# Expert outputs kept once in full fp32, split between two engines by halves of the width

**Profile.** How to read it: one execution, slowest core, us unless ns; L and a number is a source line. 1 busy time by engine, 2 the same in 40 slices (tenths; PEclk the granted TensorE clock), 3 DMA queues, 4 the chain that set the end, 5 groups by cost and what they waited for, 6 DMA issues and landing times.

```text
span 1543.7 us, 16049 instructions
## 1 busy us (share of the span) xinstructions
PE 1316.2 (85%) x6668; PEld 736.8 (48%) x6668; DVE 400.2 (26%) x1041; ACT 218.4 (14%) x487; POOL 32.2 (2%) x81
## 2 busy tenths in 40 slices
PE   6999899999999999898997895666799988877554
PEld 5885645444454453555746551221357655522111
DVE  1871411111212111224623321000145423310002
ACT  3030200010100101213402200000123212100001
POOL 0000000000000000002000000000020000000000
PEclk9999999999999999998998898887998998987877
DMA  8943599999999999963022479999970132799994
GB/s 269 396 190 137 217 411 421 420 421 421 421 421 421 421 421 419 382 237 110 1 82 82 158 304 421 421 421 421 398 283 1 35 129 72 319 421 421 421 422 198
DMA packets 89351, 462.64 MB, mean 300 GB/s; under 512 B 13578, under 2 KB 15804, under 8 KB 39612
## 3 DMA queue, kind: packets, MB, share of 16 engines
q1 hardware_dynamic: 88988, 460.52, 74.4%
q10 hardware_dynamic: 288, 1.05, 0.2%
HBM read 460.49 MB, written 1.05 MB: 299 GB/s over the span
## 4 chain that ended last, share of the span: by engine, by line
PE 40%; issue 32%; DMA 17%; DVE 5%; ACT 3%; SPq 3%; POOL 0%; ACTq 0%; POOLq 0%; DVEq 0%
PE psum L607 36%; DMA weight_ring<-w_gate 5%; DMA weight_ring<-w_down 3%; DMA weight_ring<-w_up 3%; SPq L543 3%; DMA moe_spare_slot<-w_up 2%; PE psum L1750 2%; DMA moe_spare_slot<-w_down 2%; DMA memory_keys_values<-w_down 2%; ACT columns L737 1%; PE psum L687 1%; DVE squares L1988 0%; DVE columns L745 0%; PE psum L1868 0%; ACTq L1594 0%
## 5 line engine op out<-in xcount | busy, mean ns | idle before, releaser
L607 PE MATMUL psum<-weight_ring,moe_slots 128*32 128x512 f32 (+1 forms) x1728 | 312.1, 649 | 55.0 <-DMA weight_ring<-w_gate 30.1
L607 PEld LDWEIGHTS psum<-weight_ring,moe_slots 128*32 128x32 f32 (+1 forms) x1728 | 92.2, 131 | 238.8 <-issue 233.7
L607 PE MATMUL psum<-weight_ring,moe_hiddenT 128*64 128x512 f32 (+1 forms) x768 | 165.9, 719 | 45.9 <-DMA weight_ring<-w_down 37.8
L607 PE MATMUL psum<-weight_ring,columns 128*128 128x512 f32 (+3 forms) x464 | 165.6, 517 | 6.2 <-ACT columns L737 2.8
L607 PE MATMUL psum<-columns,weight_ring 128*128 128x256 f32 x576 | 126.1, 380 | 7.0 <-ACT columns L737 7.0
L607 PEld LDWEIGHTS psum<-weight_ring,columns 128*128 128x128 f32 x464 | 84.0, 190 | 83.4 <-issue 70.1
L607 PEld LDWEIGHTS psum<-columns,weight_ring 128*128 128x128 f32 x576 | 109.0, 190 | 22.7 <-ACT columns L737 8.2
L607 PEld LDWEIGHTS psum<-weight_ring,moe_hiddenT 128*64 128x64 f32 (+1 forms) x768 | 53.3, 141 | 137.7 <-issue 137.5
L1437 ACT ACTIVATE moe_out_high<-psum,moe_slot_weight 128x512 fp32r<-128x512 f32 x48 | 30.3, 683 | 562.1 <-PE psum L607 562.1
L1394 DVE SCALAR_TENSOR_TENSOR moe_out_low<-psum,moe_slot_weight,moe_out_high 128x512 fp32r<-128x512 f32 x48 | 33.8, 746 | 254.9 <-ACT moe_out_high L1437 254.9
L607 PE MATMUL psum<-moe_pick,normed_rows 128*128 128x128 f32 x768 | 94.9, 284 | 4.6 <-DVE moe_pick L1370 4.6
(11 more groups left out here) (275 smaller groups left out, 1353.0 us busy)
## 6 DMA issues: line engine op xcount, KB each, us to landing
weight_ring<-w SPq DMA_DIRECT2D x156, 1024.0 KB, 19.8
weight_ring<-w_up SPq DMA_DIRECT2D x59, 1024.0 KB, 19.3
weight_ring<-w_gate SPq DMA_DIRECT2D x53, 1024.0 KB, 26.1
weight_ring<-w_down SPq DMA_DIRECT2D x44, 1024.0 KB, 26.9
weight_ring<-w_in SPq DMA_DIRECT2D x18, 1024.0 KB, 13.0
columns<-w SPq DMA_DIRECT2D x9, 1024.0 KB, 17.8
squares<-w SPq DMA_DIRECT2D x9, 1024.0 KB, 19.9
memory_keys_values<-w SPq DMA_DIRECT2D x9, 1024.0 KB, 19.4
```

The source lines that it names most:

```text
L607: return c.pe.matmul(o, lhsT, rhs, start=start, stop=stop)
```

**Starting point.**

| | before |
|---|---|
| time, median of 3 (lowest to highest) | 1545.2 us (1536.55 to 1551.66) |
| the profiled execution: time, span | 1544.98 us, 1543.7 us |
| PE, DVE, ACT busy | 1316.2, 400.2, 218.4 us |
| 250 to 650 us (first mixture): PE busy, granted clock, DMA share | 393.10 of 400 us, 0.99, 1.02 |
| 1521 to 1543.7 us (end): PE busy, granted clock, DMA share | 10.03 of 22.7 us, 0.65, 0.19 |

**Computes.**

```python
def expert_choice_moe(h, w_router, w_gate, w_up, w_down):
    ...
    gate, idx = lax.top_k(jnp.swapaxes(affinity, 1, 2), cap)
    x_in = jax.vmap(lambda hb, ib: hb[ib])(h, idx)
    a = jnp.einsum('becd,edf->becf', x_in, w_gate)
    u = jnp.einsum('becd,edf->becf', x_in, w_up)
    y = jnp.einsum('becf,efd->becd', jax.nn.silu(a) * u, w_down)
    y = y * gate[..., None].astype(y.dtype)
    return jax.vmap(lambda ib, yb: jnp.zeros((S, D), yb.dtype).at[ib.reshape(-1)].add(yb.reshape(-1, D)))(idx, y)
```

**Change tried.** The output of down is kept once, in fp32, scaled by the slot's weight. Down now does, within each load of the batch, the first 512 columns of all its experts and then the second 512. The first half has a signal of its own; ACT keeps it while PE works on the second, which DVE keeps. Scatter does the first half for both blocks of tokens, and then the second, each as one fp32 matmul in place of two in fp32r. The residual's additions go by halves too.

```diff
-    s.pickT = sb(f"{tag}_pickT", [P, 2, T], stack, F32R)
+    s.pickT = sb(f"{tag}_pickT", [P, 2, T], stack)
...
-    s.y_high = sb(f"{tag}_out_high", [P, D], stack, F32R)
-    s.y_low = sb(f"{tag}_out_low", [P, D], stack, F32R)
+    s.y = sb(f"{tag}_out", [P, D], stack)
...
+def tensor_down(c, s, q):
+
+    batch = side_by_side(q, s.per)
+    for load in range(2):
+        rows = [tensor_load(c, c.weights.first("down", s.m, e, load)) for e in batch]
         for half in range(2):
-            last = mm(c, c.psum[r, DOWN[half], :], s.hiddenT[:, f, r], w[:, half * 512:(half + 1) * 512],
-                      f == 0, f == KF - 1)
-        return last
-
-    return product
+            cs = slice(half * 512, (half + 1) * 512)
+            for j in range(len(rows[0])):
+                for e, (k, w) in zip(batch, [r[j] for r in rows]):
+                    r, f = rows_of(s, e), load * len(rows[0]) + k
+                    last = mm(c, c.psum[r, DOWN[half], :], s.hiddenT[:, f, r], w[:, cs], f == 0, f == KF - 1)
+                    if half == 1 and j == len(rows[0]) - 1:
+                        last.then_inc(c.used, 1)
+            if half == 0 and load == 1:
+                last.then_inc(*c.first_half.next(s.m, q))
...
 def tensor_scatter(c, s, q):
-    for t in range(TT):
-        pT = s.pickT[:, q % 2, t * P:(t + 1) * P]
-        for half in range(2):
-            o, cs = c.psum[:, OUT[2 * t + half], :], slice(half * 512, (half + 1) * 512)
-            mm(c, o, pT, s.y_high[:, cs], q == 0, False)
-            last = mm(c, o, pT, s.y_low[:, cs], False, q == s.n - 1)
-    last.then_inc(*c.scattered.next(s.m, q))
+    for half in range(2):
+        c.pe.wait_ge(*(c.out_in_v if half else c.out_in_a).of(s.m, q))
+        for t in range(TT):
+            last = mm(c, c.psum[:, OUT[2 * t + half], :], s.pickT[:, q % 2, t * P:(t + 1) * P],
+                      s.y[:, half * 512:(half + 1) * 512], q == 0, q == s.n - 1)
+        last.then_inc(*c.scattered.next(s.m, q, half))
...
 def vector_experts(c, s):
...
-            for half in range(2):
-                cs = slice(half * 512, (half + 1) * 512)
-                vec.wait_ge(*c.out_high.of(m, q - 2, half))
-                vec.scalar_tensor_tensor(out=s.y_low[:, cs], in0=c.psum[:, DOWN[half], :],
-                                         scalar=s.slot_w[:, q % 2, 0:1], in1=s.y_high[:, cs].bitcast(F32),
-                                         op0=ALU.mult, op1=ALU.subtract).then_inc(*c.out_low.next(m, q - 2, half))
+            vec.wait_ge(*half_done(c, s, "down", q - 2))
+            vec.wait_ge(*c.pick_kept.of(m, q - 2))
+            if q >= 3:
+                vec.wait_ge(*c.scattered.of(m, q - 3, 1))
+            vec.tensor_scalar(s.y[:, 512:], c.psum[:, DOWN[1], :], s.slot_w[:, q % 2, 0:1], None,
+                              ALU.mult).then_inc(*c.out_in_v.next(m, q - 2))
...
-    vec.wait_ge(*c.scattered.of(m, n - 1))
-    for t in range(TT):
-        for half in range(2):
-            cs = slice(half * 512, (half + 1) * 512)
+    for half in range(2):
+        vec.wait_ge(*c.scattered.of(m, n - 1, half))
+        cs = slice(half * 512, (half + 1) * 512)
+        for t in range(TT):
             last = vec.tensor_tensor(c.x[:, t, cs], c.x[:, t, cs], c.psum[:, OUT[2 * t + half], :], ALU.add)
-        last.then_inc(*c.x_added.next("moe", m, t))
+            if half == 1:
+                last.then_inc(*c.x_added.next("moe", m, t))
...
 def scalar_experts(c, s):
...
-            act.wait_ge(*half_done(c, s, "down", q - 2))
+            act.wait_ge(*c.first_half.of(m, q - 2))
             act.wait_ge(*c.pick_kept.of(m, q - 2))
             if q >= 3:
-                act.wait_ge(*c.scattered.of(m, q - 3))
-            for half in range(2):
-                act.activation(s.y_high[:, half * 512:(half + 1) * 512], c.psum[:, DOWN[half], :], ACT.Copy,
-                               scale=s.slot_w[:, q % 2, 0:1]).then_inc(*c.out_high.next(m, q - 2, half))
+                act.wait_ge(*c.scattered.of(m, q - 3, 0))
+            act.activation(s.y[:, 0:512], c.psum[:, DOWN[0], :], ACT.Copy,
+                           scale=s.slot_w[:, q % 2, 0:1]).then_inc(*c.out_in_a.next(m, q - 2))
```

More of the change, by code:

```diff
@@ L459, in signals @@
     c.picks, c.pick_kept = sig("pick_turned", each), sig("pick_kept", each)
-    c.out_high, c.out_low, c.scattered = sig("slots_out_high", halves), sig("slots_out_low", halves), sig("slots_scattered", each)
+    c.first_half = sig("slots_out_first_half", each)
+    c.out_in_a, c.out_in_v = sig("slots_out_in_scalar", each), sig("slots_out_in_vector", each)
+    c.scattered = sig("slots_scattered", halves)
     pieces = [("k", h) for h in range(MH)] + [("v", t, half) for t in range(TT) for half in range(2)]
@@ L1297, in tensor_wide @@
     return product
-def tensor_narrow(c, s):
-    def product(e, f, w):
-        r = rows_of(s, e)
+def tensor_down(c, s, q):
+    batch = side_by_side(q, s.per)
+    for load in range(2):
+        rows = [tensor_load(c, c.weights.first("down", s.m, e, load)) for e in batch]
         for half in range(2):
-            last = mm(c, c.psum[r, DOWN[half], :], s.hiddenT[:, f, r], w[:, half * 512:(half + 1) * 512],
-                      f == 0, f == KF - 1)
-        return last
-    return product
+            cs = slice(half * 512, (half + 1) * 512)
[7 more added lines that the diff above has]
+                last.then_inc(*c.first_half.next(s.m, q))
 def tensor_pick(c, s, q):
@@ L1342, in tensor_experts @@
         if q >= 2:
-            pe.wait_ge(*c.out_low.of(m, q - 2, 1))
             tensor_scatter(c, s, q - 2)
@@ L1355, in tensor_experts @@
             pe.wait_ge(*c.slots_in.of(m, gathered, 1))
-            tensor_halves(c, s, "down", q - 1, tensor_narrow(c, s))
+            tensor_down(c, s, q - 1)
         if q < n:
@@ L1409, in vector_experts @@
             if q >= 2:
-                vec.wait_ge(*c.scattered.of(m, q - 2))
+                vec.wait_ge(*c.scattered.of(m, q - 2, 1))
             vec.tensor_copy(s.pickT[:, q % 2], c.psum[:, PICKED, 0:T])
```

**Outcome.** The kernel now needs 0.67% more time.

The changed kernel takes 1557.68 us (median of 4 runs, 1553.37 to 1558.43) beside 1543.38 us (4 runs, 1536.55 to 1551.66): 14.3 us more at the medians. The ratio given with the result is 1.0067, with a 95% interval of 1.0037 to 1.0097. It is slower, by under 1%.

A forecast was written before the change was run, and what follows sets the result against it. PE was taken to bound the first mixture, with DMA close below, and loads the second and third. Savings of 2.5 + 2.9 + 2.7 + 3.5, about 11 us, were taken as 9.5: 1536 us, range 1527 to 1546.

The forecast's parts named there:

- The price of scatter: Scatter in the first mixture: four fp32 products at about 0.43 us, 1.7 us; 0.15 us saved a batch, 2.5 us over 16.
- Where the change acts: Steady scatter counts in the first mixture alone, where PE limits; the second and third wait for loads, so their tails count.
- Little room below PE: First mixture: DMA runs at its share of 1.02, so loads may take back some of the 2.5 us saved on scatter.
- The reordered down costs nothing: Down in each batch: the new order keeps neighbouring experts side by side and should cost the same.
- The tails: Ends of the three mixtures, last down to additions: 2.9, 2.7 and 3.5 us saved, the third done at 1532.6 us.
- a wait of 1.64 us further ahead: First mixture's end: this wait goes, and perhaps 1.3 us more behind it, as memory work precedes the additions on DVE.
- The other side: Scatter in the first mixture: at 0.85 us a product, 1.5 us more a batch, 25 us on PE, about 1560 us.

**Why the prediction was wrong.**

The main cause: in these traces a full fp32 matmul is two PE instructions of 0.44 us for 512 columns, and an fp32r one is a single instruction of 0.23 us. One full fp32 product in place of two fp32r parts therefore took a batch's scatter from 1.98 to 3.53 us, and in the first mixture, where PE sets the pace, that put 1.52 us on each batch (28.03 to 29.55 us): 19.8 us over the 13 batches from the first scatter to the fourteenth, and 19.5 us over the whole mixture (455.55 to 475.04 us), whose end the order by halves made shorter. With the new order kept and the two fp32r parts put back alone, the kernel took 1537.52 us beside 1545.88 us before, and its first mixture was 22.6 us shorter than the changed kernel's. With the old order kept and only the product made full fp32, it took 1580.55 us beside the same 1545.88 us.

- **The price of scatter: the step that failed.** The prediction took a full fp32 product for 0.43 us, from a row of down with 32 records in 7.14 us, two side by side, and came to 0.15 us saved a batch. The rate of a record (a matmul instruction in the profile) was right, but a record isn't a product of the code. A batch's down in the first mixture is 2 experts x 4 pieces of the depth x 2 halves, 16 products, and had 32 records: two each. The fp32r parts had 96 records each for 24 x 4 products: one each. Counted so, the same row gives 0.86 us a product, and the term that was put at 2.5 us saved over the 16 batches becomes an estimated 24 us lost (16 x 1.52). Measured with the order kept the same, the form cost the first mixture 22.6 us.
- **Where the change acts: right.** The prediction said that the scatter of every batch counts in the first mixture alone, where PE sets the pace, and elsewhere only the end of a mixture. With full fp32 in the first mixture alone the time was 1.0142 of before (1.0094 to 1.0190); in the second and third alone it was 0.9971 (0.9932 to 1.0010).
- **Little room below PE: right.** With the output kept as one fp32r part alone, the batches went at 27.05 us, and from 504 us on at 28.7 and 29.85 us with PE waiting for loads; the time was 1536.67 us, no better than with two parts.
- **The reordered down costs nothing: right.** The 32 records of a batch's down took 7.09 us after and 7.14 us before in the first mixture, 6.49 and 6.55 us at the end of the third. With the two fp32r parts kept, batches of the new order were 27.97 us apart for 28.03.
- **The tails: right, the third in part by luck.** The prediction had the end of each mixture, from its last down to the additions, shorter by 2.9, 2.7 and 3.5 us. From the last down's start to the end of the additions the third went from 14.91 to 11.44 us (3.5 us saved), the first from 14.99 to 13.60 us (1.4 us, and a wait of 1.64 us further ahead is gone). In the second, from down's end, it went from 6.98 to 4.95 us (2.0 us). The new order with the two parts kept gained 8.4 us at the medians, where these terms made 9.1 us. The third came out as said although its parts did not: the prediction gave the scatter 0.85 us a product, twice its price, for a slow clock. PE ran it at a granted clock of 1.00, where a full fp32 product takes 0.88 us: two errors that cancelled.
- **The other side: named, with the right size, and given too small a chance.** The prediction's strongest way to a loss was a product of 0.85 us, 25 us on PE and 1560 us in all. It gave a time slower by over 1% a chance of 0.06. That mechanism is what happened: 0.88 us a product, 22.6 us in the first mixture, and 1557.68 us after the gain of the tails.

So the sum is 22.6 us of loss in the first mixture less 8.4 us from the order by halves, 14.2 us; 14.3 us were measured. So close a fit is in part chance: 22.6 us is the difference of two profiled executions, while at the medians the form cost 20.2 us in the new order (1537.52 to 1557.68 us) and 34.7 us in the old one. Part of these differences lies ahead of the first gather, where no code differs.

**What to carry to other kernels.**

Before a rate is read from a matmul row, count what one product records: products by the code, instructions by the profile. Two fp32r parts are two instructions of 0.23 us here and one full fp32 product is two of 0.44 us, so keeping both parts of a value was cheaper as two fp32r products than as one in full fp32. A change of order and a change of form that come together are worth separating: here the order alone gained 8.4 us and the form lost more than that. And a longer product costs where its engine sets the pace, and at the end of a stage that others wait for: in the old order 22 us in the mixture of 16 batches that PE paced, none that could be told from the times in the 8 that waited for loads, where only the last scatter of each mixture stood on the path.

**What the runs showed of the hardware that was not expected.**

PE can be busy without a pause and still get the lower clock. In the changed kernel's start, before any changed code, PE's timeline has, and the kernel before has at the same place:

```profile
122.51 4.07 PE L609 MATMUL psum<-head_rms,selectors 16*128 16x256 f32 x16
126.51 6.69 PE L609 MATMUL psum<-weight_ring,columns 128*128 128x256 f32 x16
```

```profile
121.99 3.71 PE L607 MATMUL psum<-head_rms,selectors 16*128 16x256 f32 x16
125.63 3.72 PE L607 MATMUL psum<-weight_ring,columns 128*128 128x256 f32 x16
```

The stretch from 126 to 130 us, after and before (length; PE, PEld, DVE, ACT, POOL busy; granted clock, DMA share, GB/s):

```profile
126.00:130.00 4.00, 4.00 (x10) 2.86 (x9) 1.14 (x3) 0.00 (x0) 0.00 (x0) 0.50 0.00 0
```

```profile
126.00:130.00 4.00, 4.00 (x18) 3.19 (x17) 0.61 (x2) 0.38 (x1) 0.00 (x0) 1.00 0.31 86
```

The granted clock was 0.50 after, the lower of the two levels (1.2 GHz) for the whole of that stretch, and 1.00 before. PE had just done products over 16 of the 128 partitions. The dip stood in three of the seven profiles: the changed kernel, the old order with full fp32 everywhere, and full fp32 in the later mixtures alone; not with full fp32 in the first mixture alone. From the start of the products over 16 partitions to the end of the next group it is 10.5 us with the dip and 7.2 us without, so it cost some 3.3 us in each. These three reached their first gather 5.5, 9.1 and 6.8 us later than the kernel before; the rest of that was lost earlier or later on the way. Why it comes in one execution and not in another was not found, and no part of the cause above rests on it: the first mixture is measured from its own first gather.

The other lower clock went with a wait: in the old order PE idled for 2.36 us ahead of the last scatter of the third mixture, and eight full fp32 instructions took 5.40 us at a granted clock of 0.68; in the new order, without the wait, they took 3.70 us at 1.00. The wait doesn't settle it alone: in the kernel before, PE idled for 2.34 us ahead of the last scatter of the second mixture, and the clock stayed at 1.00 through the eight fp32r instructions (1098.0 to 1100.2 us).
